# Two projection chunks in rounded passes, a later state norm and other places for merge quarters in a hybrid mixer trunk

### What does this kernel compute?

```python
for l in range(2):
    h = rmsnorm(x, norm_mix_g[l])
    z = h @ w_in[l]
    z_a, z_b, z_c, z_dz, z_dxbc, z_ddt, z_g = split_cols(z, IN_SPLITS)
    y_a = mixer_spatial_gating(z_a, ...)
    y_b = mixer_pool(z_b, b_w_pool[l], b_scale[l])
    y_c = mixer_rwkv7(z_c, ...)          # delta-rule state, solved in chunks of 128
    y_d = mixer_ssd(z_dz, z_dxbc, z_ddt, ...)   # ends in rmsnorm(y * silu(zg), norm_g)
    branches = jnp.stack([y_a, y_b, y_c, y_d], axis=2)
    proj = jnp.einsum('btkc,kcd->btkd', branches, w_branch[l])
    gates = jax.nn.sigmoid(z_g).reshape(b, t, 4, 1024)
    x = x + jnp.sum(gates * proj, axis=2) @ w_out[l]
    h = rmsnorm(x, norm_ffn_g[l])
    x = x + (swiglu(h, ...) if l == 0 else moe_swiglu(h, ...))
return rmsnorm(x, norm_final_g)
```

### Which lines change?

Chunks 16 and 17 join the three-pass scheme: a third buffer, `scan_third`, at 23144, with `kk` and `st` moved to other places; ScalarE gets `scan_high(16)` and `scan_high(17)`, VectorE `scan_low(16)` and `scan_low(17)`. On TensorE, `project(l, 18, NZ)` stands ahead of the head sums. VectorE's `removal` stands behind `scan_low(18)`. The four products of D's norm leave `mixer_d` for the RWKV part, behind level 1 of its first chunk; the reciprocal stays and goes to `rms`. The table SIDE gets six quarters in place of four at `cg`, one more at `s0` for each of the two chunks, and one at `n` of the second. `y_lows(l, 3)` stands earlier, behind level 5.

```diff
--- before.py
+++ after.py
@@ -59,7 +59,7 @@
...
 N_SLOTS = 5
-SCAN_SPLIT = (14, 15, 18)
+SCAN_SPLIT = (14, 15, 16, 17, 18)
 HALF = 1024
@@ -67,9 +67,9 @@
...
-SIDE = [("cg", 4), ("sr", 4), ("kt", 3)]
+SIDE = [("cg", 6), ("sr", 4), ("kt", 3)]
 for _c in range(2):
-    SIDE += [(f"s1{_c}", 1), (f"s2{_c}", 1), (f"s3{_c}", 1)]
+    SIDE += [(f"n{_c}", _c), (f"s0{_c}", 1), (f"s1{_c}", 1), (f"s2{_c}", 1), (f"s3{_c}", 1)]
     for _v in range(6):
@@ -241,6 +241,7 @@
...
         z_w = part("z_w", 25192, [N_SLOTS, HALF])
+        scan_third = part("scan_third", 23144, [CW])
         scan_odd = part("scan_odd", 26216, [CW])
@@ -263,7 +264,7 @@
...
         cs = tiles(21648, H, P)
-        st = tiles(22672, 2, T)
+        st = tiles(12840, 2, T)
         seg1 = tiles(25192, H, P)
@@ -288,7 +289,7 @@
...
         kept = small[:, 128:128 + L * CT].rearrange("p (l j) -> p l j", l=L)
-        w_log, c_sum, aa, kk = (tiles(at, 4) for at in (26216, 27240, 9744, 23144))
+        w_log, c_sum, aa, kk = (tiles(at, 4) for at in (26216, 27240, 9744, 15976))
         e_in, e_neg, e_ex = (tiles(at, 4) for at in (7696, 8720, 22120))
@@ -469,7 +470,7 @@
...
-            return (scan_even if n % 2 == 0 else scan_odd)[:, :]
+            return {14: scan_even, 15: scan_odd, 16: scan_third, 17: scan_even, 18: scan_third}[n][:, :]
@@ -786,6 +787,7 @@
...
+                    side(f"n{c}")
                     for q in range(2):
@@ -807,8 +809,7 @@
...
                                     fill(l, st_, last)
-                        if p:
-                            side(f"s{p}{c}")
+                        side(f"s{p}{c}")
                     for v in range(LEVELS - 1):
@@ -1330,10 +1331,10 @@
...
                 mixer_b(l)
+                project(l, 18, NZ)
                 pe.wait_ge(S["krsq"], l + 1)
...
                 head_sums(l, "ss", tmp1)
-                project(l, 18, NZ)
                 mixer_c(l)
@@ -1417,7 +1418,7 @@
...
                 act.wait_ge(landed[c % RING], 16 * (c // RING + 1))
-                act.wait_ge(chunks_used, c - 3 if n > 14 else chunk0(l))
+                act.wait_ge(chunks_used, chunk0(l) + {14: 0, 15: 12, 16: 12, 17: 15, 18: 17}[n])
                 A(scan_w(n), ring[:, c % RING, :], ACT.Copy).then_inc(scan_high_ready, 1)
@@ -1449,6 +1450,8 @@
...
                 q.step(A(small[:, 63:64], eps, ACT.Exp))
+                act.wait_ge(S["pooled"], l + 1)
+                scan_high(l, 16)
                 act.wait_ge(S["d_endraw"], l + 1)
@@ -1458,6 +1461,7 @@
...
                 drain(l, "st", A(st[:, :, :], mb("st")[:, :].rearrange("p (g n) -> p g n", g=2), ACT.Copy))
+                scan_high(l, 17)
                 act.wait_ge(S["seg_ready"], NCH * l + 2)
@@ -1513,7 +1517,7 @@
...
                 for c in range(NCH):
-                    side(f"s1{c}", f"s3{c}")
+                    side(f"n{c}", f"s3{c}")
                     for v in range(LEVELS):
@@ -1566,7 +1570,7 @@
...
                     if n < N_SLOTS:
-                        act.wait_ge(chunks_used, chunk0(l) + NZ - (1 if (2 * l * N_LATE + n) % N_SLOTS < 3 else 0))
+                        act.wait_ge(chunks_used, chunk0(l) + NZ - 1)
                     A(half_slot(l, m, b), half_ring(ring, l, m, b), ACT.Copy).then_inc(z_high_ready, 1)
@@ -1952,6 +1956,8 @@
...
                     q.add(V.tensor_copy(cs[:, 2 * i:2 * i + 2, :], row[:, :, P:T]), v_seq)
+                    if i == 1:
+                        scan_low(l, 16)
                     drain(f"row{i}", TT(d_end[:, 2 * i:2 * i + 2].unsqueeze(2), row[:, :, P - 1:P], tok[:, 1, 0, 2 * i:2 * i + 2].unsqueeze(2),
@@ -1984,6 +1990,7 @@
...
                         decay_sum(l)
+                        scan_low(l, 17)
                         mix(l, 4)
@@ -1997,16 +2004,18 @@
...
                 decay_mid(l)
-                removal(l)
                 mixer_a_out(l)
                 scan_low(l, 18)
+                removal(l)
                 mix(l, 5)
...
                 m_done(dve, l, "dn")
-                q.step(V.reciprocal(rstd[:, :], rms[:, :]))
+                q.step(V.reciprocal(rms[:, :], rms[:, :]))
+
+            def mixer_d_norm(l):
                 for j in range(4):
-                    ins = V.scalar_tensor_tensor(yD[:, j, :], yD[:, j, :], par(l, "norm_d", j), rstd[:, :], ALU.mult, ALU.mult)
+                    ins = V.scalar_tensor_tensor(yD[:, j, :], yD[:, j, :], par(l, "norm_d", j), rms[:, :], ALU.mult, ALU.mult)
                     (q.add(ins, v_seq) if j == 0 else q.add(ins, S["yd_ready"]))
@@ -2162,6 +2171,10 @@
...
                             drain(f"t{lv}{c}", V.tensor_copy(tt[64:P, :, 0:64], mb(f"t{lv}{c}")[64:P, :].rearrange("p (i t) -> p i t", i=H)))
+                        if (c, lv) == (0, 1):
+                            mixer_d_norm(l)
+                        if (c, lv) == (1, 5):
+                            y_lows(l, 3)
                         if (c, lv) == (0, 5):
@@ -2181,8 +2194,6 @@
...
                     side(f"U{c}", f"O{c}")
-                    if c:
-                        y_lows(l, 3)
                     if c == 0:
                         filled(dve, l, "S")
```

### Where does the old version spend its time?

One profiled execution on the slowest core, in us unless ns is written; L12 is line 12 of the kernel. 1 busy time (PEld: TensorE's weight loads), 2 busy tenths in 40 slices (PEclk: granted clock), 3 DMA queues, 4 the chain that ended last, 5 costly groups with the idle time before them and its releaser, 6 DMA issues.

```text
span 2013.1 us, 31612 instructions
## 1 busy us (share of the span) xinstructions
PE 1992.4 (99%) x12922; PEld 1651.4 (82%) x12922; DVE 1518.5 (75%) x1498; ACT 1184.6 (59%) x1071; POOL 62.8 (3%) x56
## 2 busy tenths in 40 slices
PE   8999999999999999999999999999999999999998
PEld 8988899999999988999977777777777777777775
DVE  4888537766535779546688888888888888888887
ACT  4654445433334555444477776777767777677775
POOL 0200011000000020011000000000000000000000
PEclk9999999999999999999999999999999999999999
DMA  8523225555554523234469998999989999899994
GB/s 311 178 98 123 85 105 192 182 189 189 184 183 157 189 105 119 92 106 147 155 265 368 363 365 339 358 364 364 365 341 356 368 360 369 341 355 368 360 367 190
DMA packets 70792, 503.96 MB, mean 250 GB/s; under 512 B 8320, under 2 KB 8576, under 8 KB 9984
## 3 DMA queue, kind: packets, MB, share of 16 engines
q1 hardware_dynamic: 69792, 499.03, 66.1%
q10 hardware_dynamic: 864, 2.95, 0.4%
HBM read 500.90 MB, written 1.05 MB: 249 GB/s over the span
## 4 chain that ended last, share of the span: by engine, by line
PE 59%; DVE 2%; ACT 0%; issue 0%; DVEq 0%; ACTq 0%
PE g L536 38%; PE m L536 19%; PE m L1268 1%; DVE ring_low L2235 0%; PE m L831 0%; DVE arena L2145 0%; DVE h L2560 0%; PE m L586 0%; PE g L1030 0%; DVE rstd L2558 0%; DVE mg_low L2271 0%; PE m L1261 0%; DVE arena L2260 0%; DVE rep L2260 0%; DVE arena L2132 0%
## 5 line engine op out<-in xcount | busy, mean ns | idle before, releaser
L2295 DVE TENSOR_TENSOR ring_low<-ring,we_high 128x2048 fp32r<-128x2048 f32 x336 | 765.5, 2289 | 122.2 <-ACT we_high L1671 121.4
L1671 ACT ACTIVATE we_high<-ring 128x2048 fp32r<-128x2048 f32 x334 | 640.9, 1919 | 269.8 <-PE g L536 170.0
L536 PE MATMUL g<-h_high,ring_low 128*128 128x256 f32 x1328 | 372.2, 282 | 0.0
L536 PE MATMUL g<-we_high,hg_high 128*96 128x512 f32 x896 | 355.8, 397 | 0.0
L536 PE MATMUL g<-ring_low,hg_high 128*96 128x512 f32 x896 | 353.0, 394 | 0.0
L536 PE MATMUL g<-we_high,hg_low 128*96 128x512 f32 x896 | 352.0, 393 | 0.0
L536 PEld LDWEIGHTS g<-h_high,ring_low 128*128 128x128 f32 x1328 | 249.4, 189 | 0.0
L536 PE MATMUL g<-h_low,w_high 128*128 128x256 f32 x720 | 200.4, 282 | 0.0
L536 PE MATMUL g<-h_high,w_high 128*128 128x256 f32 x720 | 200.2, 281 | 0.0
L536 PEld LDWEIGHTS g<-we_high,hg_low 128*96 128x96 f32 x896 | 144.3, 161 | 63.3
L536 PEld LDWEIGHTS g<-we_high,hg_high 128*96 128x96 f32 x896 | 144.7, 161 | 58.8
(11 more groups left out here) (340 smaller groups left out, 3193.2 us busy)
## 6 DMA issues: line engine op xcount, KB each, us to landing
ring<-stream SPq DMA_DIRECT2D x472, 1024.0 KB, 4.8
sw<-sw_in SPq DMA_DIRECT2D x1, 1088.0 KB, 10.9
sw<-sw_in ACTq DMA_DIRECT2D x1, 1088.0 KB, 7.1
x<-x_in SPq DMA_DIRECT2D x4, 256.0 KB, 4.3
out<-h ACTq DMA_DIRECT2D x4, 256.0 KB, 2.8
cc<-cc_in SPq DMA_DIRECT2D x1, 816.5 KB, 12.2
rep<-rep_in SPq DMA_DIRECT2D x1, 768.0 KB, 13.5
rep<-rep_in ACTq DMA_DIRECT2D x1, 768.0 KB, 6.8
```

The source lines that it names most:

```text
L536: return pe.matmul(o, a, b, start=start, stop=stop, skip_group_check=True)
L1671: A(we_high[n % 3][:, :], ring[:, slot, :], ACT.Copy).then_inc(high_ready, 1)
L2295: TT(ring_low[:, slot, :], ring[:, slot, :], we_high[n % 3][:, :], ALU.subtract).then_inc(low_ready, 1)
```

### What were the times without the change?

| | before |
|---|---|
| median of 3 runs | 2014.98 us |
| profiled execution, its own time | 2014.89 us |
| its span | 2013.1 us |
| granted TensorE clock, mean | 0.998 |
| TensorE busy | 1992.4 us (99%) |
| VectorE busy | 1518.5 us (75%) |
| ScalarE busy | 1184.6 us (59%) |
| GpSimd busy | 62.8 us (3%) |
| DMA, mean over the span | 250 GB/s |

### Faster or slower?

Run time went up by 1.0%.

The changed kernel takes 2035.07 us (median of four runs, 2034.79 to 2038.51) against 2014.84 us. The ratio is 1.0105, with a 95% interval of 1.0087 to 1.0122: 20 us slower.

What follows compares the result with a forecast made beforehand. TensorE, busy 99% of the span, was taken as the bound. Per layer 2.7 - 0.7 - 0.6 - 0.6 + 1.0 = 1.8 us, 3.6 us in all, gave 2011.3 us, 8 times in 10 between 2008.3 and 2014.6.

Steps and rivals of the forecast that it cites:

- The extra quarters ahead of the scores: Merge quarters placed before the scores in each mixer fill TensorE's present waits, a gain of about 1.0 us a layer.
- Chunk 18 waits about 0.7 us for its low part: TensorE wants chunk 18 near 140.1 us, its low part ends at 140.8: an estimated loss of 0.7 us a layer.
- The rounded passes: Chunks 16 and 17 in three passes instead of plain float32 save TensorE 1.35 us each, 2.7 us a layer.
- VectorE's two subtractions a layer: For chunks 16 and 17, 2.29 us each: the first should fall into VectorE's waits, the second mostly before the mix.
- The strongest way to the other side: All 4.6 us of subtractions a layer reach TensorE's path, 1 us hidden: 0.9 us slower a layer, 2016.8 us.
- The norm in the chain: The norm's products, 1.67 us, stand between two levels of the chain and cost perhaps 0.6 us a layer.
- Branch B's low part falls due: VectorE's low part of branch B now falls due at level 5, a cost of another 0.6 us a layer.

### Why was the prediction wrong?

The prediction said 2011.3 us, 3.6 us faster; the kernel became 20 us slower. The main cause is the order of the work and not its amount. Merge quarters, the filler work of TensorE, were pulled ahead to where VectorE had not yet written the low parts of their halves. A second cause, read from the trace, is a ScalarE step held up by a later `removal`. They opened waits of TensorE of 1 to 2.5 us, and behind most of the long ones its clock fell to half. With the counts of quarters and the early low part of branch D taken out, the time fell from 2035.1 to 2022.7 us (ratios to the kernel before 1.0105 and 1.0031), which is 12 to 15 of the 20 us. With `removal` and the head sums at their old places too it fell to 2012.8 us (0.9980). Added alone to the kernel before, the counts and the early low part of D made 2035.2 us (1.0082). Within each of the two groups the shares are open. With the counts alone put back the kernel took 2032.5 us, since new waits of 3.25 and 2.65 us came in a layer, and `removal` and the head sums were only put back together.

- **"The extra quarters ahead of the scores fill about 1.0 us of the present waits."** This is the step that failed. They did fill them (the wait for the scores' mask, 1.4 us a layer, is gone). But each quarter needs its half's low part, VectorE's order was not moved with the quarters, and the prediction put the new waits for this at nothing. In layer 0 TensorE waited 2.37 us for half 6 at kt (a point of the table SIDE ahead of the scores, like cg), 2.51 us behind the scores for half 8, 0.89 us for a half in the second chunk, and 2.24 us for ScalarE, which had stood 8.5 us for a GpSimd sum of merge results. With four quarters at cg in place of six the first two of these were gone.
- **Chunk 18 waits about 0.7 us for its low part, since `removal` no longer stands ahead of it.** In the changed kernel it didn't wait; with the old order it waited 0.64 us, where none was before. But moving `removal` was booked as a gain without asking who waits for it: ScalarE, in order, for 4.28 us, and through it VectorE for 3.8 us. Putting it back together with the head sums gained about 10 us (2022.7 less 2012.8).
- **The clock was taken as constant.** It was not. Four stretches in the mixers of the two layers ran at 1.2 GHz, each behind a wait of 2.2 to 2.5 us, at about 1.7 us each. Over the whole run the mean granted clock fell from 0.998 to 0.995, which is 4 us lost of 2013 against 10 us of 2033.
- **The rounded passes save 2.7 us a layer, 5.4 in all.** Nearly right: from start to start chunks 16 and 17 take 5.9 and 5.8 us in place of 7.1 and 6.9, which is 2.3 us a layer. With only the passes and the later norm left of the change, the mixers were 2.5 and 2.4 us shorter in the profiled runs, and the whole kernel 0.20% faster (0.09 to 0.32), 2 to 6 us.
- **VectorE's two subtractions a layer mostly fit into its waits.** Right. The strongest way to the other side, that 3.6 of their 4.6 us a layer fall on TensorE's path, is refuted by the same variant: 2012.8 us with both of them in.
- **The norm in the chain costs 0.6 us a layer.** Not measured. With the norm's products put back the kernel took 2040.7 us (1.0117 against 1.0105, intervals overlapping), so there is no sign of a cost.
- **Branch B's low part falls due, 0.6 us a layer.** Right in kind: TensorE waits 1.13 us there in both layers, about twice the size. The same wait is there when the counts and D's low part alone are added to the kernel before, so it comes with them, and not with the norm or the passes.

Up to layer 0's first addition to `x` the account is: 2.3 us won by the passes, 7.4 us of new idle time, 3.4 us of clock, and 0.7 us by which the execution was late before the mixer, which makes 9.2 of 10.5 us. The other 1.3 us lie within TensorE's busy time; what they are stays open.

### What carries over to other kernels?

Filler work on a bound engine is free only if its inputs exist where it is put. When filler moves forward by some steps, count which piece is asked for at each point, and compare it with the last piece that the helper engine has written there by its own fixed order; move the helper's order too, or not at all. And when a step on one engine is moved back, look for the engine that takes its result in order: it stops everything queued behind that step. Test a change of several reorderings in the groups that belong together, since putting back one half of a pair opened waits of its own.

### What did the runs show of the hardware that was not expected?

A single wait of 2.2 to 2.7 us of TensorE, amid short products, was often followed by a stretch at 1.2 GHz, but not each time. Of six such waits in the changed kernel's mixers four were. In layer 0 the wait of 2.37 us that ended at 174.31 left the clock at 1.00, while behind the like one of 2.38 us in layer 1 it fell. In the kernel with the norm's products put back it was the other way round in layer 0: the clock fell behind the wait of 2.37 us (mean 0.91 from 170 to 190 us) and not behind the one of 2.51 us (1.00 from 190 to 210). So the cost of a wait of this length is its own length plus 0 or about 1.7 us. In the kernel with four quarters at cg one fall came behind a wait of only 1.29 us.

The clock also makes runs of one kernel differ. The ten runs of the fastest variant lay between 2010.51 us at a mean clock of 0.998 and 2015.21 us at 0.995. In the profile of the slowest one the loss lies around and behind layer 1's last addition to `x`, far from the waits of the mixers: mean clock 0.77 from 990 to 1020 us, against 0.94 in the profile of the kernel before, which is 5 us. Whether the faster runs lack just this isn't shown, since they have no profile.
